# Experts in interleaved group order, with one early gather of lower rows and one late gather of upper rows per tile

**Profiler page.** One profiled execution on the slowest core, in us unless ns is written; L12 is line 12 of the kernel. 1 busy time (PEld: TensorE's weight loads), 2 busy tenths in 40 slices (PEclk: granted clock), 3 DMA queues, 4 the chain that ended last, 5 costly groups with the idle time before them and its releaser, 6 DMA issues.

```text
span 1803.1 us, 25543 instructions
## 1 busy us (share of the span) xinstructions
PE 1757.2 (97%) x10346; PEld 1560.3 (87%) x10346; DVE 1045.4 (58%) x1303; ACT 861.3 (48%) x1093; POOL 123.7 (7%) x139
## 2 busy tenths in 40 slices
PE   9999999999999999999999999989999999999995
PEld 7888888989898899999999988878888888888872
DVE  5347764432354431322234255678989999898965
ACT  4235555232543421211122223268787888888863
POOL 0010000000000010000000000010001001000024
PEclk9999999999999999999999999989999999999997
DMA  5241111111122132222221231289999999999987
GB/s 192 83 120 31 31 33 37 36 52 47 27 82 71 50 90 71 77 71 76 71 100 52 87 132 71 85 334 402 419 411 416 415 408 414 415 417 416 413 291 262
DMA packets 140762, 329.42 MB, mean 183 GB/s; under 512 B 15978, under 2 KB 92646, under 8 KB 115941
## 3 DMA queue, kind: packets, MB, share of 16 engines
q1 hardware_dynamic: 123764, 272.25, 40.8%
q0 software_dynamic: 12128, 38.74, 5.8%
q10 hardware_dynamic: 4752, 16.78, 2.3%
HBM read 290.09 MB, written 39.87 MB: 183 GB/s over the span
## 4 chain that ended last, share of the span: by engine, by line
PE 62%; DMA 1%; DVE 1%; issue 0%; DVEq 0%; ACT 0%; ACTq 0%; POOLq 0%
PE banks L72 8%; PE banks L70 8%; PE banks L71 8%; PE banks L2228 6%; PE banks L2226 6%; PE banks L2227 6%; PE banks L2254 3%; PE banks L2252 3%; PE banks L2253 3%; PE banks L2105 2%; PE banks L2107 2%; PE banks L2106 2%; PE banks L2212 2%; PE banks L2236 1%; PE banks L2135 1%; DMA yb<-expert_rows,sidx 0%
## 5 line engine op out<-in xcount | busy, mean ns | idle before, releaser
L2725 DVE TENSOR_TENSOR low<-raw,hig 128x2048 fp32r<-128x2048 f32 x192 | 431.8, 2285 | 57.9 <-ACT hig L2427 55.8
L2427 ACT ACTIVATE hig<-raw 128x2048 fp32r<-128x2048 f32 x192 | 359.6, 1915 | 27.2 <-ACT ye L2500 14.5
L2226 PE MATMUL banks<-hig,xel 128*128 128x512 f32 x512 | 202.9, 396 | 0.0
L2228 PE MATMUL banks<-hig,xeh 128*128 128x512 f32 x512 | 200.1, 391 | 0.0
L2227 PE MATMUL banks<-low,xeh 128*128 128x512 f32 x512 | 199.6, 390 | 0.0
L70 PE MATMUL banks<-xhi,glo 128*128 128x384 f32 (+1 forms) x552 | 180.0, 326 | 1.9 <-PEq L65 1.9
L72 PE MATMUL banks<-xhi,ghi 128*128 128x384 f32 (+1 forms) x552 | 180.0, 326 | 0.0
L71 PE MATMUL banks<-xlo,ghi 128*128 128x384 f32 (+1 forms) x552 | 179.9, 326 | 0.0
L70 PE MATMUL gproj<-xhi,glo 128*128 128x384 f32 (+1 forms) x384 | 130.1, 339 | 0.0
L72 PE MATMUL gproj<-xhi,ghi 128*128 128x384 f32 (+1 forms) x384 | 125.3, 326 | 0.0
L71 PE MATMUL gproj<-xlo,ghi 128*128 128x384 f32 (+1 forms) x384 | 125.2, 326 | 0.0
(11 more groups left out here) (484 smaller groups left out, 3508.4 us busy)
## 6 DMA issues: line engine op xcount, KB each, us to landing
raw<-in_w_e_gate_dram SPq DMA_DIRECT2D x64, 1024.0 KB, 8.1
raw<-in_w_e_up_dram SPq DMA_DIRECT2D x64, 1024.0 KB, 8.6
raw<-in_w_e_down_dram SPq DMA_DIRECT2D x64, 1024.0 KB, 7.8
graw<-in_w_in_dram SPq DMA_DIRECT2D x39, 512.0 KB, 3.8
expert_rows<-ye ACTq DMA_DIRECT2D x31, 512.0 KB, 8.3
xt<-in_x_prompt_dram SPq DMA_DIRECT2D x16, 512.0 KB, 3.7
expert_rows<-nil POOLq DMA_DIRECT2D x16, 512.0 KB, 4.0
braw<-in_w_branch_dram SPq DMA_DIRECT2D x24, 256.0 KB, 3.0
```

The lines of the kernel that those rows point to most:

```text
L2226: nc.tensor.matmul(bank[:, :], xel[n % 2][:, kk, :], wh[:, k, :], start=(kk == 0), stop=False)
L2228: last = nc.tensor.matmul(bank[:, :], xeh[n % 2][:, kk, :], wh[:, k, :], start=False, stop=(kk == KC - 1))
L2427: nc.scalar.activation(hig[q % HI][:, :], raw[q % RAW][:, :], ACT.Copy).then_inc(high, 1)
L2725: nc.vector.tensor_tensor(low[q % RAW][:, :], raw[q % RAW][:, :], hig[q % HI][:, :].bitcast(F32), ALU.subtract).then_inc(lowed, 1)
```

**Starting point.**

- median of 3 executions: 1809.26 us (1807.25 to 1809.26)
- span of the profiled execution, first to last instruction: 1803.1 us (no time of its own is given for it beside these three)
- PE busy: 1757.2 us (97%)
- DVE busy: 1045.4 us (58%)
- ACT busy: 861.3 us (48%)
- POOL busy: 123.7 us (7%)
- last matmul of the experts ends: 1755.8 us
- last VectorE instruction ends: 1798.7 us

**Task.**

```python
def hier_route(xt, w_coarse, b_coarse, w_fine, b_fine):
    lc = (xt @ w_coarse + b_coarse).astype(jnp.float32)
    pc = jax.nn.softmax(lc, axis=-1)
    p_grp, grp = lax.top_k(pc, 1)                       # 1 of 4 groups
    lf_all = jnp.einsum('td,gde->tge', xt, w_fine) + b_fine
    lf = jnp.take_along_axis(lf_all, grp[:, :, None], axis=1)[:, 0].astype(jnp.float32)
    pf = jax.nn.softmax(lf, axis=-1)
    topv, topi = lax.top_k(pf, TOP_K)                   # 2 of the 8 experts of that group
    topv = topv / jnp.sum(topv, axis=-1, keepdims=True)
    return grp * EXPERTS_PER_GROUP + topi, p_grp * topv

# each expert: (silu(x @ wg[e]) * (x @ wu[e])) @ wd[e], 1024 -> 512 -> 1024
h = h + sum over the two experts of weight * expert(rmsnorm(h))
y = rmsnorm_final(h)
```

**Change tried.** The experts run in the order 0, 8, 16, 24, 1, 9, ...: position n holds expert `n % 4 * 8 + n // 4`. Both experts of a token are in one group, so the position of the lower row is below 28 for every token that has no row in a further block. Lower rows are gathered once per tile, early, in place of the upper ones; VectorE multiplies them by their weight and adds h for all nine tiles, before `closed`. Upper rows are gathered whole, once per tile, after `written`. On the four tiles of TensorE the product of h and the identity becomes the product of `yb` and the identity, and the lower rows' product with a diagonal matrix goes. Diagonal matrices of the upper weights are made ahead of the lower sums. If there are further blocks, a third gather per tile (`fx`, `wfix`) mends the lower rows.

```diff
@@ -1786,13 +1786,19 @@
...
-    assert f + 3552 + 4 * OVER * NE <= CON
+    f2 = f + 3552 + 4 * OVER * NE
+    ove = at("ove", [P, OVER], I32, f2)
+    ovg = at("ovg", [P, OVER], F32, f2 + 64)
+    held = at("held", [P, NT], F32, f2 + 128)
+    wfix = at("wfix", [P, NT], F32, f2 + 192)
+    assert OVER <= 16 and f2 + 256 <= CON
     which = [at("which", [P, 2, P], F32, OS + 49152 + 1024 * i) for i in range(2)]
     tokoh = [at("tokoh", [P, 2, NE], F32, OS + 51200 + 256 * i) for i in range(2)]
 
     wgd = io["w_e_gate"][0, :, :, :].rearrange("e (p k) n -> e p k n", p=P)
     wud = io["w_e_up"][0, :, :, :].rearrange("e (p k) n -> e p k n", p=P)
     wdd = io["w_e_down"][0, :, :, :].rearrange("e (p k) n -> e p k n", p=P)
+    expert_at = lambda n: n % NG * EPG + n // NG
     halves = [(kind, n, h) for m in range(NE + 1) for kind, n in (("g", m), ("u", m), ("d", m - 1))
               for h in range(2) if 0 <= n < NE]
     place = {half: q for q, half in enumerate(halves)}
@@ -1809,7 +1815,7 @@
     def half_src(q):
         kind, n, h = halves[q]
         k = 2 if kind == "d" else 4
-        return {"g": wgd, "u": wud, "d": wdd}[kind][n, :, k * h:k * h + k, :]
+        return {"g": wgd, "u": wud, "d": wdd}[kind][expert_at(n), :, k * h:k * h + k, :]
 
     e0 = OS + 49152
     xe = [at("xe", [P, D], F32, e0 + 4096 * i) for i in range(2)]
@@ -1830,9 +1836,8 @@
     glx = at("glx", [P, DE], F32, OS + 24576)
     htx = at("htx", [P, 4, P], F32, OS + 26624)
     yex = at("yex", [P, D], F32, OS + 28672)
-    LATE = (NE - 2) * P
+    LATE = (NE - NG) * P
     TAIL = [0, FULL, *range(1, FULL)]
-    AHEAD = 5
     spent = lambda kind, n, h: place[kind, n, h] + 1
     rows_at = [(e0, 0), (e0 + 4096, 0), (e0 + 8192, spent("u", NE - 2, 1)), (e0 + 16384, spent("u", NE - 2, 1))]
     for kind, h in (("g", 0), ("g", 1), ("u", 0), ("u", 1)):
@@ -1842,8 +1847,10 @@
             rows_at += [(hig_at[q % HI] + 4096 * i, q + 1) for i in range(2)]
     rows_at += [(e0 + 12288, spent("u", NE - 1, 1)), (e0 + 20480, spent("u", NE - 1, 1))]
     assert len(rows_at) == 2 * NT
-    ya = [at("ya", [P, D], F32, rows_at[t][0]) for t in range(NT)]
-    yb = [at("yb", [P, D], F32, rows_at[NT + t][0]) for t in range(NT)]
+    place_of = {t: i for i, t in enumerate(TAIL)}
+    yb = [at("yb", [P, D], F32, rows_at[place_of[t]][0]) for t in range(NT)]
+    ya = [at("ya", [P, D], F32, rows_at[NT + place_of[t]][0]) for t in range(NT)]
+    fx = [at("fx", [P, D], F32, 4096 * i) for i in range(2)]
     ya_in = [nc.alloc_semaphore(name=f"upper_rows_in{t}") for t in range(NT)]
     yb_in = [nc.alloc_semaphore(name=f"lower_rows_in{t}") for t in range(NT)]
     yo = [at("yo", [P, D], F32, 4096 * i if i < FULL else OS) for i in range(NT)]
@@ -1851,7 +1858,7 @@
     junk = at("junk", [P, D], F32, OS + 8192)
     ON_PE = TAIL[0:NT - 1:2]
     ON_DVE = [t for t in TAIL if t not in ON_PE]
-    dg = at("dg", [P, 2 * len(ON_PE), P], F32, OS + 12288)
+    dg = at("dg", [P, len(ON_PE), P], F32, e0 + 24576)
     fours = lambda t: t[:, :].rearrange("p (k n) -> p k n", k=4)
     twos = lambda t: t[:, :].rearrange("p (k n) -> p k n", k=2)
     with Stage(nc) as ctx:
...
@@ -1903,8 +1910,26 @@
                             if eng.engine == nc.sync.engine:
                                 e = eng.value_load(ovi[0:1, bass.ds(i * 2 + u, 1)], min_val=0, max_val=NE - 1)
                             body(i * 2 + u, e)
-                if eng.engine == nc.gpsimd.engine or eng.engine == nc.tensor.engine:
+                if eng.engine == nc.gpsimd.engine:
                     eng.wait_ge(written, 1)
+                    for i, t in enumerate(TAIL):
+                        r = rows_of(t)
+                        if i < 2:
+                            eng.wait_ge(lowered, NT)
+                        else:
+                            eng.wait_ge(fixed, i - 1)
+                        eng.indirect_dma_start(fx[i % 2][0:r, :], None, ysd,
+                                               bass.IndirectOffsetOnAxis(ap=lidx[0:r, t:t + 1], axis=0),
+                                               bounds_check=SLOTS - 1, oob_is_err=False).then_inc(fix_in[i % 2], 16)
+                if eng.engine == nc.vector.engine:
+                    for i, t in enumerate(TAIL):
+                        r = rows_of(t)
+                        eng.wait_ge(fix_in[i % 2], 16 * (i // 2) + 16)
+                        nc.vector.scalar_tensor_tensor(out=yb[t][0:r, :], in0=fx[i % 2][0:r, :], scalar=wfix[0:r, t:t + 1],
+                                                       in1=yb[t][0:r, :], op0=ALU.mult, op1=ALU.add).then_inc(fixed, 1)
+                if eng.engine == nc.tensor.engine:
+                    eng.wait_ge(written, 1)
+                    eng.wait_ge(fixed, NT)
 
         @block.sync
         def _(sp):
@@ -2020,12 +2045,12 @@
             pool.wait_ge(s0, 16 * (LATE // P // 2))
             pool.wait_ge(s1, 16 * (LATE // P // 2))
             pool.wait_ge(used, spent("u", NE - 2, 1))
-            for t in TAIL:
+            for i, t in enumerate(TAIL):
                 r = rows_of(t)
-                pool.wait_ge(used, rows_at[t][1])
-                pool.indirect_dma_start(ya[t][0:r, :], None, ysd[0:LATE, :],
-                                        bass.IndirectOffsetOnAxis(ap=sidx[0][0:r, t:t + 1], axis=0),
-                                        bounds_check=LATE - 1, oob_is_err=False).then_inc(ya_in[t], 16)
+                pool.wait_ge(used, rows_at[i][1])
+                pool.indirect_dma_start(yb[t][0:r, :], None, ysd[0:LATE, :],
+                                        bass.IndirectOffsetOnAxis(ap=sidx[1][0:r, t:t + 1], axis=0),
+                                        bounds_check=LATE - 1, oob_is_err=False).then_inc(yb_in[t], 16)
 
             def body(b, e):
                 pool.wait_ge(more_down, b + 1)
@@ -2036,28 +2061,13 @@
                 pool.indirect_dma_start(xex[:, :], None, htd,
                                         bass.IndirectOffsetOnAxis(ap=tcur[:, :], axis=0)).then_inc(more_in, 16)
             further(pool, body)
-            pool.wait_ge(s0, 16 * (NE // 2))
-
-            def lower_rows(t):
-                r = rows_of(t)
-                pool.wait_ge(used, rows_at[NT + t][1])
-                pool.indirect_dma_start(yb[t][0:r, :], None, ysd,
-                                        bass.IndirectOffsetOnAxis(ap=sidx[1][0:r, t:t + 1], axis=0),
-                                        bounds_check=SLOTS - 1, oob_is_err=False).then_inc(yb_in[t], 16)
-
-            def last_rows(t):
-                r = rows_of(t)
-                pool.wait_ge(ya_in[t], 16)
-                pool.indirect_dma_start(ya[t][0:r, :], None, ysd,
-                                        bass.IndirectOffsetOnAxis(ap=lidx[0:r, t:t + 1], axis=0),
-                                        bounds_check=SLOTS - 1, oob_is_err=False).then_inc(ya_in[t], 16)
-            for t in TAIL[:AHEAD]:
-                lower_rows(t)
             pool.wait_ge(written, 1)
             for i, t in enumerate(TAIL):
-                last_rows(t)
-                if i + AHEAD < NT:
-                    lower_rows(TAIL[i + AHEAD])
+                r = rows_of(t)
+                pool.wait_ge(used, rows_at[NT + i][1])
+                pool.indirect_dma_start(ya[t][0:r, :], None, ysd,
+                                        bass.IndirectOffsetOnAxis(ap=sidx[0][0:r, t:t + 1], axis=0),
+                                        bounds_check=SLOTS - 1, oob_is_err=False).then_inc(ya_in[t], 16)
 
         @block.tensor
         def _(pe):
@@ -2305,33 +2315,25 @@
             further(pe, body)
             pe.sem_inc(closed, 1)
 
-            def rows_of_h(t):
-                out = banks[ON_PE.index(t)]
-                for half in range(2):
-                    nc.tensor.matmul(wide(out[:, 512 * half:512 * half + 512]), ident[:, :], hrow(t, P)[:, 4 * half:4 * half + 4, :],
-                                     start=True, stop=False, skip_group_check=True)
-
             def lower(t):
                 j = ON_PE.index(t)
-                pe.wait_ge(diagonal, 1)
-                pe.wait_ge(yb_in[t], 16)
+                pe.wait_ge(lowered, place_of[t] + 1)
                 for half in range(2):
                     c = slice(512 * half, 512 * half + 512)
-                    nc.tensor.matmul(banks[j][:, c], dg[:, 2 * j + 1, :], yb[t][:, c], start=False, stop=False, skip_group_check=True)
+                    nc.tensor.matmul(banks[j][:, c], ident[:, :], yb[t][:, c], start=True, stop=False, skip_group_check=True)
 
             def upper(t):
                 j = ON_PE.index(t)
-                pe.wait_ge(ya_in[t], 32)
+                pe.wait_ge(diagonal, 1)
+                pe.wait_ge(ya_in[t], 16)
                 for half in range(2):
                     c = slice(512 * half, 512 * half + 512)
-                    last = nc.tensor.matmul(banks[j][:, c], dg[:, 2 * j, :], ya[t][:, c], start=False, stop=True, skip_group_check=True)
```

(76 more changed lines are left out.)

**Outcome.** New time over old: 0.9937, so faster.

The changed kernel takes 1794.88 us (median of 6; 1792.56 to 1798.1), the kernel before 1807.33 us (median of 6 over the same runs). The ratio is 0.9937, with a 95% interval of 0.9927 to 0.9946: 11.4 us faster.

What follows compares the result with a forecast made beforehand. Only the closing stage was to matter: gathers in full DMA queues, half-clock TensorE, then busy VectorE. Start 4 us earlier, tiles 17 us not 19, landing 1 us sooner: 6 to 8 us, so 1802.0 us (1798.5 to 1806.5, 8 in 10).

Steps and rivals of the forecast that it cites:

- The side and the place: Faster by over 0.2%, chance 0.84; only the closing stage matters, the expert loop's extra VectorE instructions staying behind TensorE.
- The last store may land 1 us sooner with no lower gathers beside it.: Closing stage: the last store, landed at 1764.99 us before, may land 1 us sooner without lower gathers beside it.
- the three terms: Closing stage: last store lands 1 us sooner, ScalarE starts 4 us earlier, nine tiles take 17 us where before 19.
- The two terms behind the landing: After the last store: ScalarE starts near 1774 us, 4 us earlier; nine tiles then take 17 us where before 19.
- Taking five sums from VectorE: Behind the last store: five lower sums leave VectorE, busy 22.4 of 31.1 us; no size of their own given.
- The way to slower: Last stretch: late gathers and output stores, 8.9 MB, share 217 GB/s, need 41 us, giving 1813 us; slower chance 0.04.

**Why the prediction was wrong.**

The prediction was 1802.0 us, within 1798.5 to 1806.5. Measured were 1794.88 us, a ratio of 0.9937, so 11.4 us faster where 6 to 8 were summed up. The main cause of the outcome is double. The early gathers start 14.3 us sooner and so are out of the DMA queues when the results of the last experts are stored: the store of the last expert but one, over which the chain of waits ran before, lands in 2.6 us and not in 7.5, the last store in 2.2 us and not in 8.5. And nine gathers, five sums on VectorE and part of TensorE's products are gone from the time behind the last store. Put back alone, the late start cost 4.7 us; given alone to the kernel before, the early start brought 6.3 us; the rest, 5.1 to 6.7 us, is the smaller work.

- **The side and the place were right.** Only the closing stage changed. The last store was issued at 1756.44 us before and 1756.41 us after, so the new order of experts cost TensorE nothing.
- **The step that failed: "The last store may land 1 us sooner with no lower gathers beside it."** It landed 6.35 us sooner in the profiles. The step reckoned with nothing but the lower gathers, and the sum has no term for an early start. With the late start kept, their going brought the landing from 8.5 to 6.1 us, so even that part was 2.4 us and not 1; the other 3.9 us are the early start. The diff announced it in two places. The limit on the early rows went from 30 experts to 28, and with it the wait for the store of position 29, which had landed only at about 1741.4 us. And the buffers' order went from tile number to place in the closing order. GpSimd's idle time of 48.42 us ahead of the first early gather was the sign of a wait whose condition the prediction left unread. With that wait put back and all else of the change kept, the kernel took 1801.03 us, a ratio of 0.9963 or 6.7 us: the 6 to 8 that the prediction had summed up for a change without an early start. That agreement is partly luck, as the three terms were forecast at 1, 4 and 2 us and measured 2.4, 2.1 and 3.1 in the profile of that kernel.
- **The two terms behind the landing were too large.** The landing to the first square was forecast to shrink by about 4 us, with near 1770 us for the first late rows. It shrank by 2.83 us (12.81 to 9.98). The first late rows were to come 5 us after the landing and came after 7.7: GpSimd's issue alone took 3.28 us, and the gather landed 7.0 us after its start. TensorE was busy until then anyway, with 8.80 us of lower products from 1758.06. The products behind them were forecast at half clock and 3.5 us and took 1.88 us at a granted clock of 1.00, straight behind the lower products, which made up for part of the delay. Then the stretch of squares and scales shrank by 1.00 us and not by 2. TensorE waited 3.93 us for the seventh tile's rows, with the gather landing in 7.49 us, and then ran at a granted clock of 0.50 (1.2 GHz of 2.4; 1777.95 to 1781.70 us), so its four products took 3.75 us where the first tile's took 1.88 us.
- **What the sum of the sums was worth.** Taking five sums from VectorE was counted as a relief, since VectorE was busy 22.4 of the last 31.1 us of the kernel before. With all nine lower sums moved back behind the matmuls and the gathers left as they are, the kernel still had a ratio of 0.9951. VectorE's share was high, but its work could be done while the first late rows were on the way. How the 5.1 to 6.7 us of the smaller work divide between the gathers and TensorE's products no run shows. The trace of the kernel before has TensorE's products on the chain of waits from 1768.80 to 1788.08 us, so they are as good a candidate as the gathers.
- **The way to slower did not come.** It put late gathers and output stores together at 217 GB/s, the rate of the last stretch before, and came to 1813 us (its own figures give about 1812). In the last 20.9 us the changed kernel moved 306 GB/s. The 217 was what the kernel before asked for in that stretch, not a ceiling. The collision is real but small: with the late gathers' bytes left out, the kernel was 2.2 us faster still, with overlapping intervals.

The last store's landing time goes with the gathers around it. It took 2.2 us with no gather queued, 4.7 us where two gathers were issued in the 1.7 us ahead of it and more behind, and 4.8, 6.1 and 8.5 us in three kernels with gathers up to the moment of its issue. The Trainium skill, in "DMA: Bandwidth & Descriptors", section "Queues, rings and completion order", states that a DMA engine goes round between the queues that have work, packet by packet. The runs agree: a store on ScalarE's queue is slowed by gathers on GpSimd's, though no semaphore ties them. The turns packet by packet no run here shows.

What stays open: by the ratios the late start costs 4.7 us, and in the profiled executions 2.6; one execution each can't settle the split between landing time and the rest any finer. Of the two parts of the early start, each was undone alone. Either makes at least eight of the nine gathers late, but with the wait for the later store put back the changed kernel lost 4.7 us, and with the buffers by tile number again only 1.1 us, with overlapping intervals. There the last store landed 2.5 us later than in the changed kernel, and the first square still came 12.2 us after its issue in both. So a landing in 2.2 us instead of 4.8 has not been shown to be worth anything in the changed kernel, and what the early start is worth there is open between 1.1 and 4.7 us. On the kernel before, its 6.3 us are clear of the noise (interval 4.2 to 8.5 us).

**What to carry to other kernels.**

When a diff changes which rows a prefetch may touch or which buffer it takes, write down the condition that releases the prefetch before and after, and read its start from the trace; an engine idle for tens of microseconds ahead of it is the place to look. Bulk transfers that are not urgent should be out of the queues before the small store that everything waits for is issued: here that order was worth 6.3 us on the kernel before, about as much as all the work that the change removed. Then check that the waiting engines are idle at that time: where they still have work, an earlier landing is hidden behind it. A high busy share of one engine in a stage isn't a price; first see whether its work fits into a wait that is there anyway.

**What the runs showed of the hardware.**

GpSimd's gathers are slower to issue while VectorE adds. An issue takes 1.00 us on its own. In the changed kernel the first late gather, beside the last lower sums, took 3.28 us; with the nine sums moved next to the late gathers, four of them took 2.03 to 2.14 us, until the sums ended at 1769.6 us, and the next 1.00. Bytes in the queue are not the reason: with late gathers that moved hardly a byte the first still took 3.27 us beside the same sums. The changed kernel's second late gather thus comes 2.3 us later, as sums were still running when the last store had landed; what that costs at the end no run shows. The Trainium skill, in "SBUF — State Buffer", section "Who interferes with whom", states that a VectorE instruction with two inputs in SBUF contends with a GpSimd instruction that reads SBUF. The sums have two inputs there, and the traces agree in direction; which access of the gather is held up, no run here shows.
